# Weight splits directly behind the product that frees their place, and softmax maxima behind a turned tile

## The diff under test

Two moves. First, the step "scores" keeps only TensorE's part; a new step "peak" holds VectorE's maximum and ScalarE's exponential of a forgetting head, and stands behind the first "turn" of the head before. Second, a split of the attention stage was placed ahead of the next *product* behind the one that frees its place, which can be several steps later in SCHEDULE; now it stands directly behind the freeing product (behind its "query_split", if it has one).

```diff
@@ schedule()
-    s += [("scores", 0)] + ka(1)[1:] + [("recip", "a", 0), ("query", 1), ("query_split", 1)]
+    s += [("scores", 0), ("peak", 0)] + ka(1)[1:] + [("recip", "a", 0), ("query", 1), ("query_split", 1)]
     for h in range(NHA):
...
         if h + 1 < NHA:
             s += [("scores", h + 1)]
         s += take[0]
...
         for part in range(parts):
-            s += [("turn", "a", h, part)] + take[1 + part]
+            s += [("turn", "a", h, part)] + [("peak", h + 1)] * (part == 0 and h + 1 < NHA) + take[1 + part]
@@ splits_at()
     key = lambda step: ("ahead", step) if step in AHEAD else step
+    order = {step: i for i, step in enumerate(SCHEDULE)}
+    attention = order["scores", 0]
+
+    def behind(step):
+
+        i = order[step] + 1
+        while SCHEDULE[i][0] == "query_split":
+            i += 1
+        return SCHEDULE[i]
+
...
         else:
             place = max(place, first_use[n - LOOK_AHEAD], first_use[WIDE_FROM])
+        if n < 0 and steps[place - 1] not in AHEAD and order[steps[place - 1]] > attention:
+            at.setdefault(behind(steps[place - 1]), []).append(u.n)
+            continue
         at.setdefault(key(steps[place]), []).append(u.n)
@@ ScalarE
-                elif kind == "scores":
+                elif kind == "peak":
                     act_scores(act, "a", step[1])
```

## The program it belongs to

```python
h = rmsnorm(x, p['mix_pre_g'])
qa, ka, va, logf, qb, kb, vb, ga, gb = in_projection(h, p['w_in'], p['b_f'])
o_a = fox_prompt(qa, ka, va, logf)          # forgetting attention, 8 heads of 64
for g, (window, dil) in enumerate(DIL_PAIRS):   # dilated attention, 3 groups x 4 heads
    parts.append(dilated_prompt(qb[...], kb[...], vb[...], group_bias(rel_bias, g, window, dil), window, dil))
o_b = combine_groups(parts, x.dtype)
x = merge_branches(x, o_a, o_b, ga, gb, ...)    # sigmoid gates, projections, w_out

# fox_prompt, one block of queries, one head:
s = jnp.einsum('bqhd,bkhd->bhqk', q_i, k) + (c_i[..., :, None] - c_t[:, :, None, :])
s = jnp.where(k_pos[None, :] <= q_pos[:, None], s, NEG_INF)
p = jax.nn.softmax(s, axis=-1)
o = jnp.einsum('bhqk,bkhd->bqhd', p, v)
```

## The kernel as it stood

| what | before |
|---|---|
| median of 3 runs | 1302.02 us |
| profiled execution | 1300.32 us |
| its span, slowest core (core 1) | 1298.4 us |
| spans of the 8 cores | 1285.3 to 1298.4 us |
| PE busy | 1215.1 us, 94% |
| DVE busy | 811.3 us, 62% |
| ACT busy | 532.1 us, 41% |
| PE share of the chain that ended last | 74% |

### One profiled run, no edit

The page is one execution under the profiler, slowest core; times in us unless marked ns, Lnnn a source line. Parts: engine busy times, 40 slices in busy tenths (PEclk is TensorE's granted clock), DMA queues, the critical chain, the costliest instruction groups (busy, mean ns, idle before and its releaser), DMA issues.

```text
span 1298.4 us, 17481 instructions; the slowest of 8 cores (1285.3 to 1298.4 us)
## 1 busy us (share of the span) xinstructions
PE 1215.1 (94%) x6563; PEld 1030.8 (79%) x6563; DVE 811.3 (62%) x1258; ACT 532.1 (41%) x956; POOL 300.9 (23%) x329
## 2 busy tenths in 40 slices
PE   0999999999999999999999999989999989889997
PEld 0678878888888888888888798678897867689997
DVE  4767636555556565656557896656444455778994
ACT  3532543231313132222335755534332433667773
POOL 3711224132313323231420001000022320313420
PEclk9899999999999999999999999889998888879999
DMA  7231112121212121221145252323225452757881
GB/s 208 66 87 49 49 33 72 42 85 57 68 49 71 50 71 50 66 76 39 65 132 161 65 97 76 108 84 90 67 76 144 130 185 69 256 163 232 298 290 58
DMA packets 42139, 134.15 MB, mean 103 GB/s; under 512 B 7839, under 2 KB 11640, under 8 KB 40936
## 3 DMA queue, kind: packets, MB, share of 16 engines
q1 hardware_dynamic: 31072, 110.90, 26.9%
q0 software_dynamic: 5600, 11.88, 3.4%
q10 hardware_dynamic: 5384, 10.26, 3.1%
HBM read 130.62 MB, written 5.91 MB: 105 GB/s over the span
## 4 chain that ended last, share of the span: by engine, by line
PE 74%; DVE 8%; issue 4%; ACT 4%; DMA 2%; POOL 1%; ACTq 0%; DVEq 0%; POOLq 0%
PE ps L912 9%; PE ps L901 9%; PE ps L900 8%; PE ps L902 8%; PE ps L867 8%; PE ps L869 8%; PE ps L868 8%; PE ps L914 3%; DVE w_lo L794 2%; PE ps L2622 2%; PE ps L2623 2%; PE ps L2624 2%; ACT w_hi L786 2%; DMA x_keep<-acc 1%; PE ps L1618 1%
## 5 line engine op out<-in xcount | busy, mean ns | idle before, releaser
L794 DVE TENSOR_TENSOR w_lo<-w_raw,w_hi 128x1024 fp32r<-128x1024 f32 (+2 forms) x243 | 264.4, 1101 | 100.9 <-ACT w_hi L786 100.1
L786 ACT ACTIVATE w_hi<-w_raw 128x1024 fp32r<-128x1024 f32 (+2 forms) x243 | 214.4, 899 | 100.5 <-PE ps L869 67.5
L867 PE MATMUL ps<-h,w_hi 128*128 128x512 f32 (+3 forms) x464 | 180.9, 390 | 3.3 <-DVE acc L2381 2.5
L869 PE MATMUL ps<-h,w_lo 128*128 128x512 f32 (+3 forms) x464 | 179.3, 386 | 0.0
L868 PE MATMUL ps<-h,w_hi 128*128 128x512 f32 (+3 forms) x464 | 179.2, 386 | 0.0
L2381 DVE TENSOR_TENSOR acc<-acc,ps 128x512 f32<-128x512 f32 x128 | 86.4, 686 | 52.2 <-PE ps L869 51.6
L900 PE MATMUL ps<-block,w_hi 128*128 128x512 f32 x288 | 112.2, 390 | 1.4 <-DVE product_sums L1024 1.4
L902 PE MATMUL ps<-block,w_lo 128*128 128x512 f32 x288 | 112.1, 389 | 0.0
L901 PE MATMUL ps<-block,w_hi 128*128 128x512 f32 x288 | 112.0, 389 | 0.0
L794 DVE TENSOR_TENSOR w_lo<-factor_sums,w_hi 128x512 fp32r<-128x512 f32 x72 | 49.7, 690 | 97.6 <-ACT w_hi L786 97.4
L786 ACT ACTIVATE w_hi<-factor_sums 128x512 fp32r<-128x512 f32 x72 | 45.3, 629 | 158.4 <-PE ps L869 68.7
(11 more groups left out here) (377 smaller groups left out, 2679.0 us busy)
## 6 DMA issues: line engine op xcount, KB each, us to landing
w_raw<-w_chunks SPq DMA_DIRECT2D x203, 512.0 KB, 4.2
x_again<-x_t ACTq DMA_DIRECT2D x4, 1024.0 KB, 8.9
x_quarter<-x_t ACTq DMA_DIRECT2D x3, 1024.0 KB, 20.7
w_raw<-w_chunks SPq DMA_DIRECT2D x8, 384.0 KB, 5.2
buf_b<-cache_b POOLq DMA_DIRECT2D x4, 512.0 KB, 4.0
h_scaled<-bias_rows POOLq DMA_DIRECT2D x14, 128.0 KB, 4.2
x_quarter<-x_t SPq DMA_DIRECT2D x1, 1024.0 KB, 20.3
h_scaled<-bias_rows POOLq DMA_DIRECT2D x6, 160.0 KB, 4.0
```

What stands on the lines that cost most here:

```text
L786: last = act.activation(dst(hi_of), src, ACT.Copy)
L794: last = dve.tensor_tensor(dst(lo_of), src, dst(hi_of).bitcast(F32), ALU.subtract)
L867: pe.matmul(out, hi, r_hi, start=(first and n == 0), stop=False, skip_group_check=not (first and end))
L869: last = pe.matmul(out, lo, r_hi, start=False, stop=(end and n == tiles - 1), skip_group_check=not (first and end))
```

## On the chip

Slower: a run takes 1.1% more time than it did.

| what | before | after |
|---|---|---|
| median of 5 runs | 1301.57 us | 1317.29 us (the three runs of the ratio: 1312.91 to 1317.29, median 1314.41) |
| ratio, 95% interval | | 1.0113 (1.008 to 1.0146) |
| profiled execution | 1300.32 us | 1312.91 us |
| its span, slowest core | 1298.4 us | 1311.0 us |
| spans of the 8 cores | 1285.3 to 1298.4 us | 1298.0 to 1311.0 us |

The kernel became 1.1% slower, not faster.

The account below looks back on a forecast made before the run. TensorE was taken to bound the attention stage (812 to 1110 us). 10 us of waits gone, about 3 us of new waits and 4 us of clock regained gave net 11 us: 1291 us, range 1279 to 1302.

Parts of the forecast that it names:

- About 7 of 12.0 us of waits on split chunks would go: Attention stage: of TensorE's 7.8 + 4.2 us waiting for low halves of split weight chunks, about 7 us go.
- The 4.3 us wait near 864 us: TensorE's longest wait, before the values product, ending a chain begun by a forgetting head's maximum and exponential; about half stays.
- About 2 of 3.1 us behind the sample exponentials would go: Attention stage: of 3.1 us attributed to ScalarE's exponential of the sample rows, with chunk splits queued behind, about 2 go.
- Turned tiles: 1 us less of waits, and 3 us of new ones at the mixes: Attention stage: about 1 of 3.2 us goes; splits ahead of some turned tiles give about 3 us back at the mixes.
- Maxima and exponentials behind the first tile would help: Forgetting heads: maximum (1.23 us) and exponential (1.12 us) yield to the first turned tile, so it is ready sooner.
- 4 us of clock would come back: TensorE's clock around the long gap (0.78) and behind the sample gap (0.50): 4 of roughly 2 + 5 us lost return.
- The other side: Dilated heads: 1 to 2 us of split before each turned tile, mixes wait, clock drops, 1311 us; chance of slower 0.09.

## Review

### Why the prediction was wrong

The forecast was 11 us faster; the kernel became 1.1% slower. The main cause, stated outright: most of the moved splits (1.05 us on ScalarE, 1.23 us on VectorE each) went ahead of a turned probability tile in two in-order queues. For some tiles of the forgetting heads TensorE had too little to do between turning a tile and needing it (one query product of about 2 us and a mix), so it waited. In the forgetting part the waits for turned tiles grew from 3.6 to 9.3 us (medians of the eight cores), the idle time from 10.7 to 16.2 us, and TensorE's busy time for the same matmuls from 157.3 to 165.1 us, with half clock behind the three longest waits. Together that is the 13.3 us by which this part became longer. With five of the 39 moved splits put back, those ahead of the three longest waits, the kernel took 1303.2 us (ratio to before 1.0021 instead of 1.0113); with splits let behind one turned tile, which puts 14 of them back altogether, 1303.1 us.

Point by point:

- **About 7 of 12.0 us of waits on split chunks would go.** Right, and a little low: 7.8 us went (to 4.2 us) on the core that was read. The 4.3 us wait near 864 us, of which half was to stay, fell to 1.0 us.
- **About 2 of 3.1 us behind the sample exponentials would go.** All 3.1 us went, but the next step of the sample work then waited 4.6 instead of 2.3 us, so the net was under 1 us.
- **Turned tiles: 1 us less of waits, and 3 us of new ones at the mixes.** This is the step that failed. On the core that was read, waits for turned tiles rose from 3.2 to 13.1 us up to 1110 us, and from 6.6 to 16.7 us up to the last mix: 10 us more instead of a net 2. The mechanism was seen and its size was not taken from rows: for each tile one has to add what now stands ahead of it in both queues and set it against TensorE's work up to the mix. For the worst tile that is three splits, a row of 0.75 us, another tile and a query's drain, 6.7 us from turn to ready, against one query product and a mix.
- **Maxima and exponentials behind the first tile would help.** Done alone, the move took 1299.0 us, ratio 0.9985 (0.9951 to 1.0018): no measurable effect. It did not cause the loss either; with the splits alone moved, two runs took 1312.0 and 1312.7 us.
- **4 us of clock would come back.** The sign failed: new waits of 2.3, 2.3 and 3.1 us for turned tiles had half clock behind them, and the forgetting part had 7.8 us more of busy time. That is more than the growth in idle time (5.5 us). The sum was also too generous at one place: around the wait of 4.3 us, at clock 0.78, TensorE was busy for only 3.67 of 8 us, so by an estimate (22% of 3.67 us) about 0.8 us was to be had there, not 2.
- **The other side, 1311 us, by splits ahead of the dilated heads' tiles.** The direction came true and the size in part (9 us slower in the forecast, about 15 us measured), at another place. With the splits moved in the dilated part alone the kernel took 1301.9 us (ratio 1.0015, 0.9983 to 1.0047): there 6.3 us of old waits were exchanged for 5.9 us of new ones. The chance of 0.09 for slower was too small for a mechanism that was known and not priced.

The Trainium skill, "PSUM — Partial Sum Buffer", section "Engine vs sequencer instructions", says that the queues of ScalarE and VectorE are strictly first in, first out. The trace agrees: a tile turned at 882.5 us was copied by ScalarE only at 887.5 us. Until 886.2 us ScalarE stood idle for 3.07 us at a query's step ahead of it in the queue, and then it made a split, from 886.5 us.

What stays open: first, how the cost divides between the two engines. With ScalarE's halves at the new places and VectorE's at the old ones the kernel took 1308.4 us (ratio 1.0066), between the kernel before and the whole change, and nearly all of that loss was busy time at a lower clock. The reverse, VectorE's halves alone, was not tried. Second, why the clock falls as often as it does: in that same kernel the waits for turned tiles (3.3 us) and for split chunks (6.4 us) were in sum as before the change, and busy time was still 164.9 us. So the 7.8 us of busy time are measured, but that all of it comes from the longer waits for tiles is not shown. Third, about 0.2 to 0.4% is left in both repaired kernels, and no run isolates it; the wait of the first dilated head's scores, 0.5 us before, is still 2.0 to 2.3 us in them.

### What to carry to other kernels

Moving helper work earlier in an in-order queue moves it ahead of everything that it passes. Before doing so, take for each thing passed the time between its release and its use on the bottleneck engine, and subtract the whole queue ahead of it; here five of the 39 moved splits did not fit, and they held four fifths of the loss. When waits on the matrix engine are priced, the clock behind them belongs in the price: here it cost more than the waits (7.8 us of busy time against 5.5 us of idle time).

### What the runs showed of the hardware

A wait of 2.3 us was followed by about 6 us of work at half clock. On one core after the change (core 4; length, busy, clock, DMA share, GB/s) it ended at 834.6 us:

```profile
834.00:836.00 2.00, 1.36 (x7) 1.00 0.80 195
836.00:838.00 2.00, 2.00 (x5) 0.51 0.17 68
838.00:840.00 2.00, 2.00 (x7) 0.50 0.31 59
840.00:842.00 2.00, 2.00 (x7) 0.50 0.50 203
```

Clock 0.50 is 1.2 GHz. All eight cores had a wait of 2.3 us there and windows at 0.50 behind it. The wait of 3.1 us that ended at 889.2 us was followed by 0.50 up to 896 us, after which TensorE, busy again since 889 us, returned to 1.00. The Trainium skill, "TensorE: Matmul & The Clock Gate", section "What's actually happening", says that the gate follows how busy TensorE has been recently; these rows agree.

That two cores of one execution can pay so differently was not expected. With ScalarE's halves of the splits moved alone, two cores stood idle for 12.6 and 12.8 us in the forgetting part, yet were busy for 166.2 and 157.0 us, at mean clocks of 0.90 and 0.97. As the metric is the slowest core, such a kernel pays for the worst of eight draws.
